# Eight convolution taps moved to ScalarE products and GpSimd sums, selection rounds moved behind step 4, weight loads in front of key stores

## The chip, the cores and the metric

The kernel runs on one core of one Trainium2 chip. The metric is the device time of one execution in microseconds. The time before is 736.61 us, the median of three runs (736.46 to 740.76).

## The reference, cut to what matters

One inference step of a two-layer decoder trunk. 528 prompt tokens (16 learned ones in front of 512) and 8 sample tokens go through both layers. Each layer does this, in fp32:

```python
q, k, v, ga, qi, wi, ki, ub, gb, uc, gc = project(h, pos, ...)      # one matrix of 1024 x 3624 columns
sc  = einsum('bqh,bqhs->bqs', w, relu(qi . ki))                      # indexer scores, 8 heads x 32
idx = top_k(sc, 132)                                                 # 132 keys of each prompt query (64 of each sample)
att = softmax(q . k_sel / 8) v_sel                                   # 8 heads x 64
pool = windows 2/4/8/16 of ub, mean minus token, 64x64 map per group
conv = silu(layer_norm(depthwise_causal_conv(uc, w, width=31) + bias))   # 256 channels, 31 taps
h = h + concat(att*silu(ga), pool*silu(gb), conv*silu(gc)) @ w_out
```

New k, v, indexer keys and the last rows of the pooling and convolution inputs are outputs too.

## The kernel before, in words

Each engine has one written-out order of instructions per layer, with semaphores between the engines (`sync_layer`, `pool_layer`, `scalar_layer`, `tensor_layer`, `vector_layer`). All weights of the input projection come in blocks (`LOADS`, numbers 0 to 29 in the order idx, cv, cg, k, q, v, ub, gb, gc, ga0, ga1), through a ring `W` of six slots. A block is not used as it is: ScalarE makes its rounded high part (`high`), and a second engine makes the rest, the scaled weight minus that high part. Blocks in `REST_ON_POOL` get the rest from GpSimd (`rest` in `pool_layer`, four instructions at line 865), and then ScalarE scales the block in place first, 2 or 4 copies, and makes the high part in one more; the others get it from VectorE (`rest` in `vector_layer`, line 1695) and ScalarE makes 2 or 4 copies in all. TensorE multiplies high by high, low by high and high by low (lines 1306 to 1308 and 1331 to 1333), 24 matmuls in a unit.

A layer runs through these stages:

- Indexer projection, then eight `conv` units (`CONV_ORDER`). Between chunks of them TensorE puts in "quads" of indexer dots (`QUADS_IN`, line 1378). ScalarE applies relu to them (`relu`), VectorE adds them up with weights into `bias` (`gather`).
- Fifteen units k, q, v, five tiles each (`KQ_ORDER`, `for n in range(3 * NT)` in `tensor_layer`). For each k and q tile ScalarE copies and squares (`kq_evac`), VectorE sums the squares (`kq_sum`), GpSimd scales, multiplies with the gain and rotates (`kq_tile`, lines 905 to 914), TensorE turns it (`kq_turn`, three units behind), ScalarE keeps it (`kq_keep`). VectorE runs the 31 taps of the convolution beside this (`tap`, `TAPS_K` and `TAPS_Q`, 2 instructions of 128x512 for a tap, accumulated in PSUM), and between tiles steps of the top-k selection (`between`). The DMA queue of SyncE stores keys (`k_store`) and loads blocks (`w_load`) in one order: k stores 0 and 1, blocks 14 to 17, k stores 2 to 4, the q row of the sample tokens, blocks 18 to 21.
- The attention loop, steps 0 to 44 (`for n in range(len(ITEMS) + PIPE)` on TensorE and ScalarE, one more on VectorE). Items are 5 tiles times 8 heads. Step n has scores of item n, the masked copy (`masked`, line 2023), exponential (line 1195), turned probabilities, and the weighing of V. `PLAN` puts the other units into the steps: ub in 0 to 3, mean in 4 and 5, gb (units ub 2 and 3) in 6, 7, 10 and 11, gc and ga behind them up to step 29, pool in 26 to 29, output units from 31. VectorE takes each unit out of PSUM (`take`), ScalarE makes its tanh (`gate_tanh`), VectorE multiplies in the step behind (`gate`). `page_scores` stand in steps 18 to 25.

The selection (`select`, lines 1784, 1789, 1791) finds the 132nd best score by rounds of 8: a round is one `max` and one `match_replace` over the tile's whole row (276, 404 or 532 columns for tiles 2, 3, 4), 17 rounds and a last mark, 35 steps a tile; tile 1 takes 7. Tile i has to be marked before item (i, 0), that is step 24 for tile 3 and 32 for tile 4. Before the loop VectorE runs tiles up to `EARLY_TO`; in the loop `late(n)` runs up to six steps while n < 5 and two of tile 4 in others, but for steps in `NO_ROUND`.

Of the kernel before, what the change touches and what calls it, by code (L numbers as in the profile page):

```python
# [84 lines left out]
REST_ON_POOL = [FIRST[G["k"]] + 2, FIRST[G["k"]] + 3, FIRST[G["q"]], FIRST[G["q"]] + 1, FIRST[G["v"]], FIRST[G["v"]] + 1] + list(range(FIRST[G["ub"]], FIRST[-1]))  # L85
# [13 lines left out]
def plan():  # L99
# [15 lines left out]
    for i in range(NT):  # L115
# [57 lines left out]
CONV_END, PD_END, LN_END = 2 * CONV_W + 12, 14, 7  # L173
# [56 lines left out]
def program(nc, a, o):  # L230
    ctx = ExitStack()
    with ctx:
# [328 lines left out]
        gate_s = stage("gate_ready")  # L561
        st_t, st_k = stage("state_turned"), stage("state_kept")
# [47 lines left out]
        def dot_bank(p):  # L610

            k = p % DOT_BANKS
            return A[:, k, :] if k < 4 else R[:, k - 2, :]

# [26 lines left out]
        def sync_layer(sp, l):  # L641
# [111 lines left out]
            for m in range(18, 22):  # L753
                w_load(m)
# [83 lines left out]
        def pool_layer(pool, l):  # L838
# [35 lines left out]
            def rotate(z, heads, hd, half, i, n, tab, tmp, s):  # L874
# [8 lines left out]
                s.did(pool.tensor_tensor(tb[:, :, 0:half], z[:, :, half:2 * half], sin[:, :, 0:half].broadcast_to([r, heads, half]), ALU.mult))  # L883
                s.did(pool.tensor_tensor(tb[:, :, half:2 * half], z[:, :, 0:half], sin[:, :, half:2 * half].broadcast_to([r, heads, half]), ALU.mult))
# [32 lines left out]
            rest(10)  # L917
            rest(11)
            rest(12)
            pool.wait_ge(*gam_s.at(32))  # L920
            for n in range(2 * NT):
                kq_tile(n)
                if n == 0:
                    rest(13)
                if n in (5, 6):
                    rest(11 + n)

            for m in range(20, 24):
                rest(m)
# [17 lines left out]

            for m in (24, 25):
                rest(m)
# [32 lines left out]
        def scalar_layer(act, l):  # L982
# [74 lines left out]

            def kq_evac(n):
# [36 lines left out]
            for n in range(10):  # L1095
# [8 lines left out]
                if n == 7:  # L1104
                    half_tanh(0)
# [1090 lines left out]
```

## Time and profile before

| | before |
|---|---|
| median of three runs | 736.61 us |
| the profiled execution, its own time | 738.43 us |
| its span | 737.1 us |
| TensorE clock, mean granted | 0.974 |
| busy: TensorE, VectorE, ScalarE, GpSimd | 93%, 71%, 46%, 42% |
| HBM read and written | 64.05 and 7.61 MB |

The span is the time from the first to the last instruction of the one profiled execution. Busy times are of instructions that compute; an engine that is not busy waits or issues. A TensorE matmul's end is modelled, so a TensorE that shows as busy can hold short gaps. The clock is given as a share of full speed; it has two levels, 2.4 and 1.2 GHz. L865 is line 865 of the kernel; line 1695 is a helper of VectorE, so it is told apart by its tiles.

### The profile page before, as it was taken

The page shows a single profiled execution, that of the slowest core. Times are in us where ns is not written, and L with a number is a line of the kernel's source. Part 1 is how long each engine was busy: PE and PEld are TensorE (multiplying, and loading weights), DVE is VectorE, ACT ScalarE, POOL GpSimd, SP SyncE. Part 2 cuts the span into 40 slices and gives each one's busy share as a digit, 9 for nine tenths or more (in the row PEclk, how much of TensorE's full clock was granted, in tenths as well). Part 3 has the DMA queues.
Part 4 walks back from the last instruction along what each step waited for, and adds up shares of the span by engine and source line. Part 5 has one row for each costly group of instructions (what it writes and reads, how often), then busy time and mean ns, then how long its engine had stood idle before and what let it go on. Part 6 is the DMA issues. An engine that isn't in the chain of part 4 may idle for free.

```text
span 737.1 us, 14658 instructions
## 1 busy us (share of the span) xinstructions
PE 688.2 (93%) x5314; PEld 576.1 (78%) x5314; DVE 521.5 (71%) x1312; ACT 342.5 (46%) x884; POOL 311.1 (42%) x463
## 2 busy tenths in 40 slices
PE   5999989799889989999999998978989898999998
PEld 5987868588787777768999686757878787777797
DVE  4358989899977876445733998999997795722232
ACT  5747536245946433333245762734484643332202
POOL 1403599963947600111250259997384861000000
PEclk9999999899989999999999999999998998999999
DMA  5460240314223525015016213131423164401302
GB/s 206 141 196 19 69 135 30 116 36 145 59 89 112 201 70 199 0 58 174 22 59 190 58 60 101 75 116 36 145 59 89 58 174 145 172 1 58 103 20 109
DMA packets 54984, 71.97 MB, mean 98 GB/s; under 512 B 12977, under 2 KB 30585, under 8 KB 54881
## 3 DMA queue, kind: packets, MB, share of 16 engines
q1 hardware_dynamic: 54802, 70.96, 30.0%
q8 instruction: 42, 0.69, 0.4%
q14 instruction: 29, 0.24, 0.1%
q10 hardware_dynamic: 111, 0.08, 0.0%
HBM read 64.05 MB, written 7.61 MB: 97 GB/s over the span
## 4 chain that ended last, share of the span: by engine, by line
PE 43%; DVE 21%; POOL 14%; ACT 10%; DMA 5%; issue 4%; SPq 2%; DVEq 0%; POOLq 0%; ACTq 0%
PE R L1347 16%; DVE bias L1791 5%; DVE small L1789 4%; PE R L1331 4%; PE R L1332 3%; PE R L1333 3%; POOL small L907 3%; ACT W_r L986 3%; ACT W L986 3%; PE R L1490 3%; DVE W_r L1695 3%; POOL kz L911 3%; PE A L1519 2%; PE A L1277 2%; POOL kz L909 2%
## 5 line engine op out<-in xcount | busy, mean ns | idle before, releaser
L1331 PE MATMUL R<-x_hi,W_r 128*128 128x268 f32 x448 | 138.6, 309 | 5.9 <-DVE cc L1695 1.8
L865 POOL TENSOR_TENSOR W_r<-W,W_r 128x256 fp32r<-128x256 f32 x128 | 92.1, 751 | 114.7 <-ACT W_r L986 114.0
L1333 PE MATMUL R<-x_hi,W_r 128*128 128x268 f32 x448 | 132.4, 295 | 0.0
L1332 PE MATMUL R<-x_lo,W_r 128*128 128x268 f32 x448 | 132.2, 295 | 0.0
L1347 PE MATMUL R<-yT,W 128*128 128x268 f32 (+2 forms) x768 | 124.2, 318 | 0.0
L1347 PEld LDWEIGHTS R<-yT,W 128*128 128x128 f32 x768 | 106.9, 190 | 15.8 <-issue 7.1
L1306 PE MATMUL R<-W_r,x_hi 128*128 128x512 f32 (+2 forms) x252 | 98.8, 392 | 15.1 <-DVE W_r L1695 11.5
L1331 PEld LDWEIGHTS R<-x_hi,W_r 128*128 128x128 f32 x448 | 88.6, 198 | 22.0 <-issue 10.6
L1307 PE MATMUL R<-W_r,x_hi 128*128 128x512 f32 (+2 forms) x252 | 95.6, 379 | 0.0
L1308 PE MATMUL R<-W_r,x_lo 128*128 128x512 f32 (+2 forms) x252 | 95.2, 378 | 0.0
L1332 PEld LDWEIGHTS R<-x_lo,W_r 128*128 128x128 f32 x448 | 88.9, 198 | 0.0
L1333 PEld LDWEIGHTS R<-x_hi,W_r 128*128 128x128 f32 x448 | 88.6, 198 | 0.0
L1193 ACT ACTIVATE pm<-zi,small 128x16 f32<-128x16 f32 x64 | 19.4, 304 | 141.5 <-PE A L1277 123.4
L1695 DVE SCALAR_TENSOR_TENSOR A<-uext,params,A 128x512 f32<-128x512 f32 x116 | 77.9, 743 | 0.0
L1306 PEld LDWEIGHTS R<-W_r,x_hi 128*128 128x128 f32 (+1 forms) x252 | 47.6, 189 | 28.5 <-DVE W_r L1695 15.0
L968 POOL TENSOR_TENSOR KV<-KV,ubx 128x256 f32<-128x256 f32 x64 | 50.1, 816 | 40.0 <-DMA KV<-in_cache_k 20.6
L1791 DVE MATCH_REPLACE8 bias<-small,bias 128x276 f32<-128x276 f32 (+3 forms) x106 | 58.0, 549 | 0.0
L1789 DVE MAX8 small<-bias 128x8 f32<-128x276 f32 (+3 forms) x106 | 57.3, 558 | 0.9
L977 POOL TENSOR_TENSOR row<-row,bufB 128x268 f32<-128x268 f32 (+2 forms) x21 | 11.9, 567 | 101.8 <-ACT bufB L1172 101.8
L1308 PEld LDWEIGHTS R<-W_r,x_lo 128*128 128x128 f32 (+1 forms) x252 | 47.7, 189 | 8.9
L1307 PEld LDWEIGHTS R<-W_r,x_hi 128*128 128x128 f32 (+1 forms) x252 | 47.8, 190 | 7.5
L986 ACT ACTIVATE W<-W,params 128x256 f32<-128x256 f32 (+1 forms) x104 | 49.9, 548 | 0.0
(277 smaller groups left out, 1300.4 us busy)
## 6 DMA issues: line engine op xcount, KB each, us to landing
W<-in_w_in SPq DMA_DIRECT2D x52, 512.0 KB, 4.8
KV<-in_cache_k SPq DMA_DIRECT2D x32, 256.0 KB, 2.9
W<-in_w_out SPq DMA_DIRECT2D x8, 1024.0 KB, 7.5
KV<-in_cache_v SPq DMA_DIRECT2D x32, 256.0 KB, 3.4
ubx<-qkv_rows SPq DMA_DIRECT2D x16, 256.0 KB, 3.4
out_new_k_prompt<-kz SPq DMA_DIRECT2D x8, 256.0 KB, 2.0
out_new_v_prompt<-V SPq DMA_DIRECT2D x8, 256.0 KB
out_y_prompt<-W SPq DMA_DIRECT2D x8, 256.0 KB
```

The lines of the kernel that those rows point to most:

```text
L865: done = pool.tensor_tensor(w_raw(m, W_r)[part], w_raw(m)[part], w_high(m, W_r)[part].bitcast(F32), ALU.subtract)
L986: return act.activation(out, in_, ACT.Copy, scale=scale)
L1306: pe.matmul(out, x_hi[:, kc, rows], hi, start=(kc == 0), stop=False)
L1307: pe.matmul(out, x_hi[:, kc, rows], lo, start=False, stop=False)
L1308: m = pe.matmul(out, x_lo[:, kc, rows], hi, start=False, stop=(kc == KC - 1))
L1331: pe.matmul(out, hi[:, cols], x_hi[:, kc, toks], start=(kc == 0), stop=False)
L1332: pe.matmul(out, hi[:, cols], x_lo[:, kc, toks], start=False, stop=False)
L1333: m = pe.matmul(out, lo[:, cols], x_hi[:, kc, toks], start=False, stop=(kc == KC - 1))
L1347: m = pe.matmul(R[:, k, 0:hi - lo], W[:, slot(x), kc % 4, 128 * (u[1] % 4):128 * (u[1] % 4) + 128], yT[:, kc, lo:hi], start=(kc == 0), sto ...
L1695: return dve.scalar_tensor_tensor(out=out, in0=a0, scalar=s, in1=a1, op0=op0, op1=op1)
L1789: tk_s.did(dve.max(best, field))
L1791: tk_s.did(dve.match_replace(field, best, field, GONE))
```

## The change

Eight taps (numbers 23 to 30) are taken from VectorE. ScalarE multiplies the shifted input with the tap's weight into one of four buffers in `bufA` and `bufB` (`products`), GpSimd adds it to `cc` (`add_product`), 16 of each for two channel halves. They stand in ScalarE's order behind q and v tiles (`PRODUCTS_BEHIND`), in GpSimd's behind the last tile, 4 before blocks 20 and 21 and 12 behind. The column means wait for the last addition. The quads of indexer dots come one chunk of units earlier. Rests of blocks 8 and 9 go from VectorE to GpSimd, those of 13, 16 and 17 from GpSimd to VectorE. GpSimd's rotation makes its swapped product in one instruction, not two. SyncE's order is k store 0, blocks 14 to 17, k stores 1 to 4, blocks 18 to 21, the q row. Turns of the last three q tiles come one unit later. High block 22 moves to step 0, 23 to 1, 24 to 2, 25 to 3. Before the loop tile 2 is finished, tile 3 gets 12 steps and tile 4 none; in the loop every step from 4 on outside `NO_ROUND` has three steps, of tile 3 first and then of tile 4.

```diff
-REST_ON_POOL = [FIRST[G["k"]] + 2, FIRST[G["k"]] + 3, FIRST[G["q"]], FIRST[G["q"]] + 1, FIRST[G["v"]], FIRST[G["v"]] + 1] + list(range(FIRST[G["ub"]], FIRST[-1]))
+REST_ON_POOL = list(range(FIRST[G["k"]], FIRST[G["q"]] + 1)) + list(range(FIRST[G["ub"]], FIRST[-1]))
-QUADS_IN = {("conv", 1, 0): {7: 0}, ("conv", 0, 1): {3: 1, 7: 2}, ("conv", 1, 1): {4: 3}, ("conv", 2, 0): {1: 4, 6: 5},
-            ("conv", 2, 1): {3: 6}, ("conv", 3, 0): {1: 7, 6: 8}, ("conv", 3, 1): {3: 9}}
+QUADS_IN = {("conv", 1, 0): {3: 0, 7: 1}, ("conv", 0, 1): {3: 2, 7: 3}, ("conv", 1, 1): {4: 4}, ("conv", 2, 0): {1: 5, 6: 6},
+            ("conv", 2, 1): {3: 7}, ("conv", 3, 0): {1: 8, 6: 9}}
+TURN_BEHIND = {3: 0, 4: 1, 5: 2, 6: 3, 7: 4, 8: 5, 9: 6, 11: 7, 12: 8, 13: 9}
-HIGH_AT = {1: 22, 2: 23, 3: 24, 4: 25, 7: 26, 8: 27, 13: 28, 14: 29}
-TAPS_K, TAPS_Q = (3, 3, 3, 3, 3), (3, 3, 3, 3, 4)
+HIGH_AT = {0: 22, 1: 23, 2: 24, 3: 25, 7: 26, 8: 27, 13: 28, 14: 29}
+TAPS_K, TAPS_Q = (3, 3, 3, 2, 2), (2, 2, 2, 2, 2)
+TAPS_D = sum(TAPS_K + TAPS_Q)
+ADDED = [(j, c) for j in range(TAPS_D, CONV_W) for c in range(2)]
+PRODUCTS_BEHIND = {6: 1, 7: 1, 8: 1, 9: 1, 12: 3, 13: 3, 14: 3, 15: 3}
 NO_ROUND = (9, 10, 12, 16, 18)
-EARLY_TO, EARLY_REST = {1: 2 * LOW_ROUNDS + 3, 2: 32, 3: 28, 4: 6}, 5
+EARLY_TO, LATE_FROM = {1: 2 * LOW_ROUNDS + 3, 2: 2 * ROUNDS + 1, 3: 12}, 4
...
-            for n in range(2):
-                k_store(n)
+            k_store(0)
             for m in range(14, 18):
                 w_load(m)
-            for n in range(2, NT):
+            for n in range(1, NT):
                 k_store(n)
+            for m in range(18, 22):
+                w_load(m)
...
-            rest(10)
-            rest(11)
-            rest(12)
+            for m in range(8, 13):
+                rest(m)
...
+            def add_product(k):
+                c = ADDED[k][1]
+                if k == 0:
+                    pool.wait_ge(*conv_s.at(2 * TAPS_D))
+                pool.wait_ge(*prod_s.at(k + 1))
+                if k >= 2:
+                    pool.wait_ge(*cadd_s.at(k - 1))
+                cadd_s.did(pool.tensor_tensor(cc[:, c, N_META:NTOK], cc[:, c, N_META:NTOK], product_at(k), ALU.add))
+            for k in range(4):
+                add_product(k)
+            rest(20)
+            rest(21)
+            for k in range(4, len(ADDED)):
+                add_product(k)
+            rest(22)
+            rest(23)
...
+            def products(n):
+                for _ in range(PRODUCTS_BEHIND.get(n, 0)):
+                    k = next(made)
+                    j, c = ADDED[k]
+                    if k < 4:
+                        act.wait_ge(*cv_s.at(4))
+                    else:
+                        act.wait_ge(*cadd_s.at(k - 3))
+                    prod_s.did(copy(product_at(k), uext[:, c, N_META + j:NTOK + j], prm[:, 16 + CONV_W * c + j:17 + CONV_W * c + j]))
...
             def late(n):
-                if n < EARLY_REST:
-                    select(2)
-                    select(3)
-                if n not in NO_ROUND:
-                    select(4)
-                    if n < EARLY_REST:
-                        select(2)
-                        select(3)
-                    select(4)
+                if n >= LATE_FROM and n not in NO_ROUND:
+                    for _ in range(3):
+                        select(3 if steps_of[3] <= 2 * ROUNDS else 4)
```

## Rows read from the trace of the kernel before

**Rows 1.** The page: busy us and share of each engine.
```profile
PE 688.2 (93%) x5314; PEld 576.1 (78%) x5314; DVE 521.5 (71%) x1312; ACT 342.5 (46%) x884; POOL 311.1 (42%) x463
```

**Rows 2.** Windows: PE, PEld, DVE, ACT, POOL busy (instructions), PEclk, DMA share, GB/s.
```profile
74.60:172.30 97.70, 90.73 (x796) 72.72 (x794) 92.69 (x202) 45.09 (x86) 76.65 (x104) 0.95 0.26 82
187.00:272.20 85.20, 77.34 (x580) 67.27 (x582) 70.18 (x185) 46.59 (x144) 51.64 (x66) 0.96 0.33 107
427.80:525.00 97.20, 87.19 (x795) 69.26 (x796) 93.43 (x200) 45.09 (x86) 76.50 (x104) 1.00 0.25 83
540.00:630.00 90.00, 81.03 (x582) 70.68 (x584) 69.14 (x185) 46.73 (x145) 51.86 (x66) 0.91 0.32 102
```

**Rows 3.** Waits of TensorE, 74.6 to 172.3: total us, times, longest.
```profile
PE R L1306 <- DVE W_r L1695: 5.4, 3, 2.5
```

**Rows 4.** Timeline of SyncE's queue: start us, us, what.
```profile
100.93 2.74 SPq L662 DMA_DIRECT2D W<-in_w_in  x4
...
134.95 2.00 SPq L662 DMA_DIRECT2D W<-in_w_in  x4
```

**Rows 5.** Timeline of ScalarE: start us, us, what [idle before].
```profile
138.83 2.71 ACT L986 ACTIVATE W_r<-W,params 128x512 fp32r<-128x512 f32 x4 [9.14 <-DMA W<-in_w_in]
...
182.39 1.69 ACT L986 ACTIVATE W<-W,params 128x256 f32<-128x256 f32 x4
...
185.37 1.69 ACT L986 ACTIVATE W<-W,params 128x256 f32<-128x256 f32 x4
```

**Rows 6.** Timeline of GpSimd.
```profile
99.89 0.25 POOL L905 TENSOR_SCALAR small<-small 128x8 f32<-128x8 f32 x1
...
106.09 0.24 POOL L905 TENSOR_SCALAR small<-small 128x8 f32<-128x8 f32 x1
...
157.17 0.47 POOL L914 TENSOR_TENSOR kz<-rot_tmp 128x128 f32<-128x128 f32 x1
...
188.00 2.14 POOL L936 TENSOR_TENSOR bufA<-ubx 128x542 f32<-128x542 f32 x2
```

**Rows 7.** Timeline of VectorE.
```profile
95.27 4.02 DVE L1695 SCALAR_TENSOR_TENSOR A<-uext,params,A 128x512 f32<-128x512 f32 x6
...
106.29 2.76 DVE L1695 SCALAR_TENSOR_TENSOR W_r<-W,params,W_r 128x512 fp32r<-128x512 f32 x4 [1.91 <-ACT W_r L986]
...
139.59 4.92 DVE L1695 SCALAR_TENSOR_TENSOR W_r<-W,params,W_r 128x512 fp32r<-128x512 f32 x4 [1.97 <-ACT W_r L986]
...
168.97 0.58 DVE L1789 MAX8 small<-bias 128x8 f32<-128x404 f32 x1
...
170.26 0.58 DVE L1789 MAX8 small<-bias 128x8 f32<-128x404 f32 x1
...
187.04 0.70 DVE L1789 MAX8 small<-bias 128x8 f32<-128x532 f32 x1
...
218.65 0.71 DVE L1789 MAX8 small<-bias 128x8 f32<-128x532 f32 x1
...
220.20 0.72 DVE L1789 MAX8 small<-bias 128x8 f32<-128x532 f32 x1
```

**Rows 8.** Windows of line 1789 alone: DVE busy (instructions), PEclk, DMA share, GB/s.
```profile
187.00:272.20 85.20, 7.01 (x10) 0.96 0.33 107
```

**Rows 9.** Windows of line 1791 alone; each replacement counts two instructions, its load too.
```profile
187.00:272.20 85.20, 7.75 (x20) 0.96 0.33 107
```

**Rows 10.** Waits of VectorE, 187.0 to 272.2: total us, times, longest.
```profile
DVE yT L1695 <- ACT gt L1155: 5.6, 7, 1.5
```

**Rows 11.** The gates of VectorE: ns minimum, median, maximum.
```profile
L1695 DVE SCALAR_TENSOR_TENSOR yT<-gt,yT x32: 430/439/2615, 194.2 to 636.7; 128x268 f32<-128x268 f32 x32
```

**Rows 12.** Timeline of TensorE.
```profile
132.81 0.39 PE L1308 MATMUL R<-W_r,x_lo 128*128 128x512 f32 x1
133.04 0.39 PE L1306 MATMUL R<-W_r,x_hi 128*128 128x512 f32 x1
...
172.29 0.22 PE L1490 MATMUL R<-kT,qT 64*16 64x16 f32 x4
```

More of the change, by code:

```diff
@@ L922, in pool_layer @@
                 kq_tile(n)
[L923 to L928, printed above, removed]
+            def add_product(k):
[14 more added lines that the diff above has]
+            rest(23)
+            for m in (24, 25):
                 rest(m)
@@ L1056, in scalar_layer @@
             idx_keep(4)
+            made = iter(range(len(ADDED)))
+            def products(n):
[7 more added lines that the diff above has]
+                    prod_s.did(copy(product_at(k), uext[:, c, N_META + j:NTOK + j], prm[:, 16 + CONV_W * c + j:17 + CONV_W * c + j]))
             def kq_evac(n):
@@ L1097, in scalar_layer @@
                     relu(p)
-                if n in (0, 1):
-                    high(6 + n)
-                if n in (4, 5):
+                if n in (0, 2):
+                    high(6 + n // 2)
+                if n in (4, 5, 6, 7):
                     high(4 + n)
-                if n in (6, 7):
-                    high(4 + n)
-                if n == 7:
+                if n == 8:
                     half_tanh(0)
@@ L1114, in scalar_layer @@
                     high(13)
-                if n >= 3:
-                    kq_keep(n - 3)
+                if n in TURN_BEHIND:
+                    kq_keep(TURN_BEHIND[n])
             for n in range(NT, 2 * NT):
-                if n in (5, 6):
-                    scale_block(11 + n)
+                if n in (6, 7):
+                    high(10 + n)
                 if n == 9:
@@ L1123, in scalar_layer @@
                 kq_evac(n)
-                if n in (5, 6):
-                    high_block(11 + n)
-                kq_keep(n - 3)
+                kq_keep(TURN_BEHIND[n])
+                products(n)
             for n, i in enumerate(KQ_ORDER):
@@ L1148, in scalar_layer @@
                         kik_s.did(copy(qpage[part, :, 2 * (j % 2) + j // 2, :], qi_rep[part, j // 2::2, :]))
+                products(2 * NT + n)
             def gate_tanh(g):
@@ L1180, in scalar_layer @@
             new_state(conv_new, CONV_STATE, 1)
+            products(3 * NT)
             for n in range(len(ITEMS) + PIPE):
@@ L1763, in gather, with gather_four @@
                 last[i, lo] = acc_s.n
+            def gather_four(quad):
+                for p in range(4 * quad, 4 * quad + 4):
+                    gather(p)
             steps_of, mark, slot_of = {1: 0, 2: 0, 3: 0, 4: 0}, {}, {1: 3, 2: 0, 3: 1, 4: 2}
@@ L1825, in vector_layer @@
                 _, m, h = u
-                if u == ("conv", 1, 1):
-                    rest(7)
-                for quad in QUADS_IN.get(u, {}).values():
-                    for p in range(4 * quad, 4 * quad + 4):
-                        gather(p)
+                quads = QUADS_IN.get(u, {})
+                for kc in quads:
+                    if kc < KC - 1:
+                        gather_four(quads[kc])
                 wait_unit(dve, u)
@@ L1836, in vector_layer @@
                     evD.did(dve.tensor_tensor(bufB[:, m - 2, tok(h)], src, row[:, tok(h)], ALU.mult))
+                if u == ("conv", 1, 0):
+                    rest(6)
                 if u == ("conv", 0, 1):
-                    rest(6)
-                if u == ("conv", 2, 1):
-                    rest(8)
-                if u == ("conv", 3, 0):
-                    rest(9)
+                    rest(7)
+                if KC - 1 in quads:
+                    gather_four(quads[KC - 1])
                 if m >= 2:
-                    between(1)
+                    between(1 if u == ("conv", 2, 0) else 2)
             conv_in(0)
@@ L1848, in vector_layer @@
             for n in range(2 * NT):
-                for _ in range((TAPS_K + TAPS_Q)[n]):
+                for x in range((TAPS_K + TAPS_Q)[n]):
                     tap(j)
                     j += 1
-                if n % NT == NT - 1:
-                    rest(14 if n < NT else 18)
-                    rest(15 if n < NT else 19)
+                    if n % NT == NT - 1 and x < 2:
+                        rest((14 if n < NT else 18) + x)
+                if n == 1:
+                    rest(13)
+                if n in (6, 7):
+                    rest(10 + n)
                 kq_sum(n)
                 between(2)
-            assert j == CONV_W and acc_s.n == ACC_END
+            assert j == TAPS_D and acc_s.n == ACC_END
             dve.wait_ge(*st_k.at(2))
@@ L1882, in vector_layer @@
                 for i in EARLY_TO:
-                    if steps_of[i] < EARLY_TO[i] and (i < 4 or steps_of[2] == EARLY_TO[2]):
+                    if steps_of[i] < EARLY_TO[i]:
                         select(i)
```

36 lines of the change are left out of this document (19 added, 17 removed).

## The prediction

> **What bounds the kernel now.** I read the busy shares first: TensorE is busy 93% of the span, VectorE 71% [rows 1]. So the change can give back TensorE's waits, its half-clock stretches, and no more. Next I cut each layer in two by windows [rows 2]. Stage A is the k, q and v projections (74.6 to 172.3, in layer 2 427.8 to 525.0). TensorE idles there 97.7 - 90.7 = 7.0 us in layer 1, where the clock of 0.95 costs about 0.05 x 97.7 = 4.9 more, and 97.2 - 87.2 = 10.0 us in layer 2 at clock 1.00. Stage B is steps 4 to 28 of the attention loop, from VectorE's first selection of step 4 to its last copy of step 28 (187.0 to 272.2 and 540.0 to 630.0). There TensorE idles 7.9 and 9.0 us, and VectorE is busy 70.2 and 69.1.
>
> The waits say who is late in A: 5.4 of the 7.0 us are for rests made by VectorE [rows 3]. Behind them stand weight loads: four are issued at 100.93 and four at 134.95 [rows 4], each time after key stores and the q row, which wait for GpSimd's tiles; ScalarE stood 9.14 us for the second lot [rows 5]. GpSimd's tile chain is the second pace: one tile each 6.20 us (99.89 to 106.09), the last ended at 157.6 [rows 6], with three rests in between. VectorE has no slack in A either: 92.7 busy of 97.7.
>
> **Stage A, part by part.** Taps: 8 of 31 leave VectorE, 16 instructions at 0.67 us (six in 4.02) [rows 7], so -10.7 us a layer. Rests: VectorE loses two (blocks 8, 9, before A) and gains three in A (13, 16, 17), each two instructions of 0.69; GpSimd the reverse. The four instructions for blocks 18 and 19 took 4.92 where 2.76 is undisturbed pace: both engines read SBUF at the time [rows 7].
>
> Loads: blocks 14 to 17 now wait for one key store less, so they go out when the last k unit frees a slot (about 95.5 to 99), 5 us earlier. Blocks 18 to 21 no longer stand behind the q row: they go out in the last q unit, near 124, against 134.95. Sums: a load takes 4 us to land, ScalarE's two copies 1.3, VectorE's two 1.4; block 18 is ready at about 130, the v unit asks for it at 131. So both stalls go. What is late next? GpSimd starts tile 0 some 2 us earlier (82 against 84.5: the gathers end one quad sooner, so the last block is scaled sooner), and runs ten tiles at 6.05 (one small rotate instruction less), with no rest between: done at 142.5, 15 us earlier. TensorE paces its units at 24 x 0.23 = 5.5 us [rows 12], plus a turn, and asks for the last tile at 150. No wait. The rests in front of tile 0 (8 to 12, 2.8 each) lie beside the gathers.
>
> So A shrinks by 7.0 + 4.9 = 11.9, and starts 1.5 earlier: first scores at 159 instead of 172.3 [rows 12]. Bounds: if the waits are only moved, 2 us; if all of it holds, 14.4.
>
> **The seam.** Now sixteen additions on GpSimd and sixteen products on ScalarE come. No row of before has such an addition; the nearest is the window sum of 542 columns, two in 2.14, so 1.04 each [rows 6]. Four are made at once after the last tile; rest 21 then waits for ScalarE behind the fourth v unit and ends at 158.7; twelve more end at 171.2. The mean that needs them comes at step 4, TensorE's 159 + 4 x 3.1 = 171.4, so nothing is lost. But ScalarE waits in order: its last product follows the twelfth addition, 167.8, and everything behind stands in its queue, first the exponentials. It then does a high block in each of steps 0 to 3, one step per 2.98 us [rows 5]; item 3's exponential ends at 167.8 + 3 x 2.98 + 0.3 = 177.0, and VectorE's scores of item 5 wait for it. So VectorE begins the selections of step 4 at 177.2, against 187.0: a lead of 9.8 us, not of 13 or more. VectorE was through with its earlier rounds at 153: it idles for most of 24 us. That idle time is the price of holding rounds until step 4. Bounds of the lead: 2 and 14.
>
> **Stage B, the sum that decides.** In steps 4 to 28 before there are 10 maxima, 10 replacements and one mark, 7.0 + 7.8 and some 0.4, 15.2 us in all [rows 8, 9]. The new plan brings tile 3 to 12 steps and tile 4 to none before the loop, so 23 + 35 = 58 remain, three a step in the 20 steps outside the exempt list. A pair on 404 columns takes 1.29 (168.97 to 170.26), on 532 columns 1.55 (218.65 to 220.20) [rows 7]: 23 x 0.65 + 34 x 0.78 + 0.4 = 41.9 us. VectorE's floor for B is 70.2 - 15.2 + 41.9 = 96.9 us, in layer 2 69.1 - 15.2 + 41.9 = 95.8. Stage B took 85.2 and 90.0. VectorE becomes the bound in it, even without one wait. Its waits for TensorE and for page products vanish, as those run ahead. Those for ScalarE's gate tanh (5.6 us in seven places [rows 10]) stay in part: the copy in, tanh, gate chain stands alone in odd steps (about 0.5 each), and once behind two long tanhs (1.5). I keep 3.5. B becomes 100.4 and 99.3.
>
> Layer 1: 177.2 + 100.4 = 277.6 against 272.2, +5.4. Layer 2: lead the same, 530.2 + 99.3 = 629.5 against 630.0, -0.5. Behind step 28 nothing is selected, and the output units on TensorE set the pace as before. Sum +4.9. The profiled execution took 738.4 (span 737.1), so 743.3; on the median of 736.6 that is **741.5 us**, 0.7% longer.
>
> What GpSimd's reads do to VectorE: the gate, which reads two tiles of SBUF, took 0.43 to 2.6 us [rows 11], while a maximum of step 4, at 187.04 beside GpSimd's work, took the same 0.70 as a quiet one [rows 7]. So I put no surcharge on the selections, and on the three more rests in A up to 3 us, which GpSimd's 8 us to spare hide. The Trainium skill, SBUF — State Buffer, section "Who interferes with whom", says that a VectorE instruction with two SBUF inputs contends with a GpSimd instruction that reads SBUF and one with a single such input does not. By that rule, the trace agrees; and by it the new additions are a cost for taps and gates that run beside them, none for rounds.
>
> **Rivals.**
> (a) TensorE still bounds B, because the extra rounds fit in VectorE's gaps. For: VectorE shows 15 and 21 us idle there [rows 2]. Against: the rounds add 26.7. Then the lead of 9.8 survives twice: 717.
> (b) Half way: gate waits vanish and the lead is 13: 4.9 - 2 x 3.2 - 2 x 3.5 = -8.5, so 728.
> (c) Slower: TensorE's clock. TensorE has some 77 us of work in B, which becomes 100 long, so 23 us of waits a layer instead of 8. Before, B with 7.9 of idle ran at a clock of 0.96, with 9.0 at 0.91 [rows 2]. If it falls to about 0.8, a 24-matmul unit in a half-clock stretch takes 6.2 instead of 3.1 us, and with its turns and weighings it is longer than VectorE's step of 4 us and decides there. It decides from the point at which a unit meets the slow level in a step with work besides. Some three such stretches a layer, 1.3 us each: +8, so 749.5. The Trainium skill, TensorE: Matmul & The Clock Gate, section "HAM oscillation", tells of such waits throttling a kernel again and again. By that section this rival would be the rule. In the trace it is open: layer 1's waits of A go with a clock of 0.95, layer 2's larger ones with 1.00 [rows 2].
> (d) The new order in A only moves the stall (ScalarE's products in front of v copies, GpSimd's tiles behind five rests), the lead is 4: 4.9 + 2 x 5.8, so 753.
>
> **How the numbers follow.** Forecast 0.45, (a) 0.12, (b) 0.11, (c) 0.20, (d) 0.12. One per cent, 7.4 us, is about what a measurement of this kernel can tell from no change. Faster: (a), (b) without its part above 729, 0.21. Slower: (c), (d), and the upper edge of the forecast, 0.35. Within 1%: 0.44. The forecast's own range, a lead of 2.5 us more or less in each layer and gate waits of 0 to 5 a layer, is 730 to 748. The range for 8 in 10 leaves out (a) and the end of (d): 725 to 756.
>
> **What would show it.** Right: first scores of layer 1 near 159 and no wait of TensorE over 1 us in A; four loads out before 125; VectorE idle from 153 to 177 but for a few copies; 58 selections between its steps 4 and 28 and VectorE over 93% busy there; B near 100 us in both layers; in B TensorE waiting 20 us and more, most of it for VectorE. Wrong: B under 92 (then (a)), first scores after 165 (then (d)), a clock under 0.85 in B with TensorE busy through (then (c)), or the additions over 1.3 us each.

## The result, and the profile after

The changed kernel takes 760.2 us (median of four), the kernel before 737.0 in the same comparison: 1.0297 times, 95% interval 1.0254 to 1.0340. The profiled execution took 759.1 us, with a span of 757.5. The forecast for this execution was 743.3, so 15.8 us are missing.

The page of the changed kernel, busy us and share of each engine (before: [rows 1]):

```profile
PE 697.3 (92%) x5314; PEld 588.6 (78%) x5314; DVE 507.7 (67%) x1284; ACT 362.6 (48%) x914; POOL 348.8 (46%) x457
```

VectorE has 14 us less to do, and the kernel is 3% longer. So time must be lost where its work went, not by its amount. The windows of the changed kernel, in the manner of [rows 2]: stage A of layer 1, the seam to the first selection of step 4, stage B of both layers (from that selection to the last copy of step 28), and steps 20 to 28 of both layers:

```profile
74.60:159.20 84.60, 84.60 (x793) 68.89 (x791) 74.46 (x157) 46.65 (x90) 74.66 (x87) 1.00 0.30 95
159.20:178.90 19.70, 15.07 (x117) 13.71 (x116) 2.64 (x19) 16.23 (x35) 19.70 (x20) 1.00 0.45 130
178.90:283.00 104.10, 84.78 (x580) 74.40 (x582) 92.64 (x238) 45.77 (x143) 52.60 (x65) 0.87 0.27 83
545.60:649.40 103.80, 84.83 (x582) 74.33 (x582) 90.20 (x238) 45.96 (x143) 52.94 (x65) 0.85 0.25 83
232.20:278.70 46.50, 33.67 (x219) 28.61 (x219) 43.51 (x99) 12.37 (x41) 16.50 (x20) 0.85 0.39 126
600.00:645.00 45.00, 32.86 (x217) 27.62 (x216) 42.54 (x98) 13.20 (x42) 16.60 (x20) 0.85 0.39 130
```

and steps 20 to 28 of the kernel before:

```profile
235.30:268.00 32.70, 29.65 (x230) 24.92 (x229) 26.14 (x62) 12.50 (x43) 16.04 (x21) 1.00 0.51 178
591.00:625.80 34.80, 31.47 (x225) 26.70 (x224) 25.42 (x63) 12.36 (x41) 15.27 (x20) 0.90 0.52 167
```

Stage A is all that the change wants: TensorE is busy in 84.60 of 84.60 us at clock 1.00, in place of 90.73 of 97.70 at 0.95. In the seam VectorE works for 2.64 of 19.70 us. Stage B is 104 us long in both layers. The worst of it are steps 20 to 28: the plan before had no selection there, the new one has 25 (58 less the 33 of steps 4 to 19; one of them stands behind the copy that ends the window). VectorE's busy time grows by 17 us and the steps by 13.8 and 10.2.

What VectorE waits for in the two stages B (total us, times, longest; three lines of layer 1, then of layer 2; before: [rows 10]):

```profile
DVE yT L1726 <- ACT gt L1184: 4.3, 7, 1.0
DVE yT L1925 <- PE R L1363: 3.6, 2, 2.4
...
DVE zi L2054 <- ACT rel L1225: 0.6, 2, 0.4
...
DVE yT L1726 <- ACT gt L1184: 5.8, 7, 2.4
DVE yT L1925 <- PE R L1363: 4.6, 2, 3.8
...
DVE zi L2054 <- ACT rel L1225: 0.7, 1, 0.7
```

The first line is the tanh of a product that VectorE wrote itself, the second a unit of TensorE, the third an exponential. (A wait of 2.8 us for an exponential ends where each window begins. It belongs to the seam.)

The waits for TensorE have two sources. TensorE could start these units only when VectorE had freed their banks, and then it made them at half clock, wholly or in part. The windows of two units of 24 matmuls in layer 2:

```profile
560.61:566.14 5.53, 5.53 (x24) 5.53 (x25) 2.00 (x9) 2.01 (x8) 5.44 (x6) 0.50 0.04 11
567.63:570.86 3.23, 3.23 (x27) 3.10 (x25) 2.93 (x6) 0.33 (x2) 1.34 (x2) 1.00 0.10 14
```

The first took 5.53 us at clock 0.50, the second 3.23 at 1.00, and behind the first VectorE stood idle for 3.8 us.

TensorE in its turn waits for VectorE's copies. Its timeline in step 22 (start, us, what, idle before it):

```profile
249.37 0.59 PE L1361 MATMUL R<-x_hi,W_r 128*128 128x268 f32 x1 [4.74 <-DVE yT L1925]
```

The table below is used for all runs. It gives the time of VectorE's first masked score copy in each layer, and how long loop steps 0 to 4, 4 to 20 and 20 to 28 took, from such copy to such copy, in the profiled execution. The ratio is against the kernel before, run beside it. The profiled executions of e1 (739.8 us) and f3 (759.6) were slower than most of these kernels' runs, so small differences in their steps count for nothing.

| kernel | median | ratio (95%) | layer 1: start, 0-4, 4-20, 20-28 | layer 2 |
|---|---|---|---|---|
| before | 737.0 | | 175.3, 11.5, 48.4, 32.8 | 528.4, 11.5, 51.1, 34.8 |
| changed | 760.2 | 1.030 (1.025-1.034) | 159.5, 16.3, 56.4, 46.5 | 526.2, 16.3, 57.5, 45.0 |
| e1 rounds as before | 734.7 | 0.991 (0.987-0.994) | 164.1, 23.1, 51.5, 31.8 | 520.6, 24.0, 47.7, 33.7 |
| e2 before, new rounds | 770.5 | 1.042 (1.038-1.046) | 171.3, 12.7, 54.2, 45.5 | 546.1, 12.7, 54.2, 45.4 |
| e3 25 selections left out | 734.1 | 0.993 (0.990-0.996) | 160.5, 16.3, 57.6, 33.6 | 517.5, 16.3, 58.1, 35.1 |
| e4 packed | 766.6 | 1.037 (1.033-1.041) | 159.7, 16.3, 73.1, 33.5 | 530.5, 16.3, 72.3, 33.5 |
| f1 filled | 744.4 | 1.010 (1.006-1.013) | 159.3, 30.5, 49.9, 33.9 | 523.1, 28.3, 50.1, 32.3 |
| f2 rounds behind | 762.9 | 1.036 (1.032-1.041) | 160.9, 16.3, 59.4, 44.3 | 528.5, 16.3, 59.8, 45.2 |
| f3 filled, behind | 754.9 | 1.020 (1.012-1.028) | 160.0, 30.2, 55.3, 33.6 | 529.4, 27.9, 56.7, 31.7 |
| f4 taps back | 756.7 | 1.026 (1.022-1.030) | 169.7, 12.7, 51.7, 45.4 | 535.4, 12.7, 51.8, 45.2 |
| g1 filled, mark at 8 | 734.6 | 0.994 (0.991-0.997) | 161.7, 23.1, 49.6, 31.9 | 514.1, 23.1, 51.2, 32.2 |
| g2 old rounds, one mark at 8 | 741.6 | 1.001 (0.997-1.006) | 164.0, 24.3, 50.4, 34.2 | 527.4, 20.7, 48.0, 34.7 |
| g3 taps back, old rounds | 736.1 | 1.000 (0.997-1.003) | 173.7, 11.9, 48.4, 33.5 | 529.5, 11.9, 48.4, 35.1 |
| g4 tiny scalar | 768.1 | 1.040 (1.034-1.046) | 158.8, 25.7, 53.1, 45.4 | 533.4, 25.7, 53.6, 45.3 |
| h1 scores again | 756.6 | 1.025 (1.021-1.029) | 160.0, 16.3, 57.7, 46.1 | 525.8, 16.3, 56.0, 47.3 |
| h2 old rounds, both marks at 8 | 728.9 | 0.987 (0.983-0.991) | 163.8, 13.5, 53.4, 32.1 | 520.3, 12.8, 48.3, 35.8 |
| h3 four taps, filled | 734.9 | 0.997 (0.994-1.000) | 165.7, 18.6, 51.3, 31.7 | 519.5, 18.6, 50.0, 34.4 |
| h4 even fill | 733.2 | 0.987 (0.978-0.996) | 160.2, 18.4, 51.8, 34.0 | 516.2, 17.6, 52.4, 33.1 |
| i1 fewer early | 734.2 | 0.994 (0.991-0.996) | 162.9, 18.8, 52.5, 32.3 | 515.4, 18.8, 52.5, 34.4 |

### The profile page after: what moved, and what is told of

It is laid out like the page before. It is cut to its first block, busy times and chain, and to the rows that moved or that the text cites. A ratio compares the mean times of both kernels' runs of the same rounds, so it can differ in the third digit from the quotient of the medians.

```text
span 757.5 us, 14682 instructions
## 1 busy us (share of the span) xinstructions
PE 697.3 (92%) x5314; PEld 588.6 (78%) x5314; DVE 507.7 (67%) x1284; ACT 362.6 (48%) x914; POOL 348.8 (46%) x457
## 4 chain that ended last, share of the span: by engine, by line
PE 51%; POOL 19%; DVE 16%; ACT 7%; issue 7%; DMA 1%; SPq 0%; POOLq 0%; ACTq 0%; DVEq 0%
PE R L1377 16%; PE R L1361 5%; POOL small L917 5%; PE R L1362 4%; PE R L1363 4%; POOL kz L921 4%; DVE small L1824 3%; POOL kz L919 3%; DVE bias L1826 3%; PE R L1520 2%; ACT W L1005 2%; DVE kz L2011 2%; PE R L1336 2%; DVE yT L1726 2%; PE A L1549 2%
## 5 line engine op out<-in xcount | busy, mean ns | idle before, releaser
L1361 PE MATMUL R<-x_hi,W_r 128*128 128x268 f32 x448 | 144.3, 322 | 22.3 <-DVE yT L1925 16.7
L1362 PE MATMUL R<-x_lo,W_r 128*128 128x268 f32 x448 | 137.1, 306 | 0.0
L1363 PE MATMUL R<-x_hi,W_r 128*128 128x268 f32 x448 | 137.1, 306 | 0.0
L1377 PE MATMUL R<-yT,W 128*128 128x268 f32 (+2 forms) x768 | 125.9, 321 | 0.0
L1361 PEld LDWEIGHTS R<-x_hi,W_r 128*128 128x128 f32 x448 | 93.9, 210 | 38.8 <-DVE yT L1925 20.1
L1377 PEld LDWEIGHTS R<-yT,W 128*128 128x128 f32 x768 | 108.6, 193 | 15.8 <-issue 7.1
L874 POOL TENSOR_TENSOR W_r<-W,W_r 128x256 fp32r<-128x256 f32 x120 | 84.2, 737 | 65.1 <-ACT W_r L1005 65.1
L1336 PE MATMUL R<-W_r,x_hi 128*128 128x512 f32 (+2 forms) x252 | 97.0, 385 | 2.9 <-DVE W_r L408 1.9
L1337 PE MATMUL R<-W_r,x_hi 128*128 128x512 f32 (+2 forms) x252 | 94.4, 375 | 0.0
L1362 PEld LDWEIGHTS R<-x_lo,W_r 128*128 128x128 f32 x448 | 94.1, 210 | 0.0
L1363 PEld LDWEIGHTS R<-x_hi,W_r 128*128 128x128 f32 x448 | 93.6, 209 | 0.0
L987 POOL TENSOR_TENSOR KV<-KV,ubx 128x256 f32<-128x256 f32 x64 | 52.6, 854 | 59.6 <-DMA KV<-in_cache_k 39.2
L996 POOL TENSOR_TENSOR row<-row,bufB 128x268 f32<-128x268 f32 (+2 forms) x21 | 11.9, 568 | 107.3 <-ACT bufB L1201 107.3
L1336 PEld LDWEIGHTS R<-W_r,x_hi 128*128 128x128 f32 (+1 forms) x252 | 47.0, 187 | 13.6 <-DVE W_r L1726 2.9
L1726 DVE SCALAR_TENSOR_TENSOR A<-uext,params,A 128x512 f32<-128x512 f32 x84 | 57.2, 745 | 0.0
L1520 PE MATMUL R<-kT,qT 64*16 64x16 f32 (+4 forms) x160 | 37.6, 435 | 11.8 <-DVE small L2054 11.8
```

The source lines that it names most:

```text
L874: done = pool.tensor_tensor(w_raw(m, W_r)[part], w_raw(m)[part], w_high(m, W_r)[part].bitcast(F32), ALU.subtract)
L1336: pe.matmul(out, x_hi[:, kc, rows], hi, start=(kc == 0), stop=False)
L1337: pe.matmul(out, x_hi[:, kc, rows], lo, start=False, stop=False)
L1361: pe.matmul(out, hi[:, cols], x_hi[:, kc, toks], start=(kc == 0), stop=False)
L1362: pe.matmul(out, hi[:, cols], x_lo[:, kc, toks], start=False, stop=False)
L1363: m = pe.matmul(out, lo[:, cols], x_hi[:, kc, toks], start=False, stop=(kc == KC - 1))
```

## The experiments

### What the rounds cost, and where

**e1**, the changed kernel with the plan of rounds of before:

```diff
-EARLY_TO, LATE_FROM = {..., 2: 2 * ROUNDS + 1, 3: 12}, 4
+EARLY_TO, EARLY_REST = {..., 2: 32, 3: 28, 4: 6}, 5
...
             def late(n):
+                (the body of before)
```

> The changed kernel (760.2 us) with the selection plan of the kernel before: tile 3 gets 28 steps and tile 4 six before the loop, up to six steps in each of loop steps 0 to 4, two of tile 4 behind them, none from step 20 on. Taps on ScalarE and GpSimd, loads and rests stay as changed. Theory P (place): the loss is made in loop steps 20 to 28, where 27 selection steps were added to a VectorE that had no room (46.5 and 45.0 us there against 32.7 and 34.8). Then these 24 us go, the 19 selection steps more ahead of the loop are 11 us of which 7.5 are hidden, and the kernel comes to 726 to 742 us. Theory S (sum, that of the prediction): only VectorE's whole load in the stage of steps 4 to 28 counts, so the stage goes back from 107 to the 85 and 90 us of before: 716 to 725. Theory T (the moved taps, the additions and their queue are the loss): the time stays over 752.

734.7: the plan of rounds costs 25 us by the medians and 29 by the ratios, and without it the change is 0.9% faster than before. The range of P holds, but not its whole picture: steps 20 to 28 are back, while steps 0 to 4 take 23 and 24 us in place of 16. That is taken up below. T falls.

**e2**, the opposite exchange on the kernel before:

> The kernel before (737 us) with the changed selection plan alone: 12 steps of tile 3 ahead of the loop, nothing in loop steps 0 to 3, three in each other step outside the exempt ones. Theory P: steps 20 to 28 become as long as in the changed kernel, and the lead that the new stage A gives is not there: 760 to 775 us. Theory S: 737 plus 15 and 9 us for VectorE's bound, less some for the emptier stretch ahead: 752 to 761. Theory T: under 745, the plan is harmless.

770.5, as P had it. Steps 20 to 28 are as long as in the changed kernel (45.5 and 45.4), with none of the other edits.

**e3**, the changed kernel without the selections of steps 20 to 28:

```diff
-                        select(3 if steps_of[3] <= 2 * ROUNDS else 4)
+                        i = 3 if steps_of[3] <= 2 * ROUNDS else 4
+                        if n < 20:
+                            select(i)
+                        elif steps_of[i] <= 2 * ROUNDS:
+                            steps_of[i] += 1
```

> The changed kernel without the 27 selection steps of loop steps 20 to 28, all of tile 4 (left out: tile 4's best keys are not all found, so its output is another). It gives the price of those instructions where they stand. Theory P: 24 us less, 733 to 739, as the whole surplus of steps 20 to 28 over the kernel before is theirs. Theory S: VectorE bounds the whole stage, so all 2 x 27 x 0.73 = 39 us come back: 719 to 725. Theory C (TensorE's half-clock stretches, started by waits elsewhere): under 10 us less, over 750.

734.1, 26 less; P again, and C is out. The expectation counts 27 selections a layer, but there were 25, so it is 0.52 us for each of the 50 left out. That is less than the 0.70 us that one takes on 532 columns. In steps 20 to 28 VectorE worked 16.7 and 15.0 us less, and the steps were 12.9 and 9.9 us shorter. So there the selections had filled 3.8 and 5.2 us of waits.

**e4**, all 58 in steps 4 to 19:

```diff
-                if n >= LATE_FROM and n not in NO_ROUND:
-                    for _ in range(3):
+                if LATE_FROM <= n < 20 and n not in NO_ROUND:
+                    for _ in range(6 if n < 7 else 5):
```

> The changed kernel with all 58 selection steps of the loop in steps 4 to 19 (six in steps 4 to 6, five in the eight others outside the exempt ones), none from step 20 on. The same instructions in the same stage. Theory S: the sum is the same, so is the time: 757 to 763. Theory P: steps 20 to 28 get their 24 us back, steps 4 to 19 have 11 us of idle VectorE a layer for 20 us more work, which costs 8 to 10 a layer: 750 to 756. Theory C: more and longer waits of TensorE in steps 4 to 19, at a lower clock: over 765.

766.6, and P misses by 10. Its time is C's, but its mechanism isn't, as far as VectorE's waits tell: those for TensorE's units are 2.9 us in layer 1 and 3.5 in layer 2, in the changed kernel 3.6 and 4.6. The windows of this run, steps 4 to 20 of layer 1:

```profile
175.96:249.11 73.15, 53.78 (x342) 47.06 (x341) 61.51 (x167) 35.59 (x106) 37.99 (x49) 0.78 0.14 39
```

and of the changed kernel, the same steps:

```profile
175.83:232.21 56.38, 46.90 (x326) 41.79 (x326) 45.23 (x130) 35.35 (x106) 39.17 (x49) 0.88 0.18 49
```

VectorE was busy 61.51 - 45.23 = 16.3 us more, and the steps are 16.8 us longer. It stands idle 11.6 us in the one, 11.2 in the other (2.8 us of each are the seam's last exponential): 25 more selections filled none of its gaps. So both P and S were half of it. In steps 4 to 20 a selection costs its whole time, and VectorE's waits come on top of the work. In steps 20 to 28 it costs two thirds to three quarters of it (e3).

**h1**, TensorE's clock on the path or not:

```diff
-                m = pe.matmul(R[0:r, k, 0:min(w, 512)], lhs, kT[...], start=True, stop=True)
+                for _ in range(4 if 20 <= n < 28 else 1):
+                    m = pe.matmul(R[0:r, k, 0:min(w, 512)], lhs, kT[...], start=True, stop=True)
```

> The changed kernel, and in loop steps 20 to 27 TensorE makes each score matmul four times over (same operands, same result), some 2 us of work for each pair of steps, in the stretch in which it waits 3 to 5 us for VectorE's copies. Theory C (TensorE's half-clock stretches are on the path in steps 20 to 28): its granted clock there rises from 0.77 to 0.93 to over 0.95 and these steps take 3 us less in each layer: 752 to 756. Theory D (VectorE's own work is the time there, 22.6 of 23.9 and 20.9 of 22.6 us busy): the clock may rise, the time stays: 758 to 763.

The windows of this run, steps 20 to 28 of the two layers:

```profile
233.90:279.96 46.06, 42.57 (x267) 34.10 (x267) 43.09 (x99) 12.33 (x41) 16.54 (x20) 0.93 0.38 126
598.15:645.47 47.32, 42.47 (x270) 34.29 (x269) 43.23 (x99) 12.34 (x41) 16.12 (x20) 0.93 0.36 123
```

TensorE is busy 9 us more, its clock is 0.93 in place of 0.85, and the steps take 46.1 and 47.3 us, before it 46.5 and 45.0. The whole kernel came out at 756.6, between D's range and C's, with an interval that overlaps the changed kernel's, and not by these steps. TensorE had more work in this run, but VectorE was busy 43.1 of the 46.1 us, so that work didn't set the pace. The clock is a consequence there, not a cause.

In steps 4 to 12, where it is 0.76 to 0.88, no run tried it. But the trace of the changed kernel shows it where VectorE waits: the units that VectorE waited for ran at half clock, wholly or in part. In layer 1 one of them took 1.6 us more than at full clock (194.32 to 199.10), and a wait of 1.2 us (until 187.18) stood behind matmuls at half clock that had lost more than that. In layer 2 these are 2.3 us (the unit from 560.61) and 0.8. An estimate from these rows is that the half clock made 2.8 and 3.1 us of VectorE's idle time in B.

### The order within a step, and the moved taps

**f2** takes `late(n)` from behind `gate` to the end of the step, behind `take`:

> The changed kernel with its own plan of rounds, but each step's three selections stand at the end of the step, behind VectorE's copies out of PSUM, not in front of them. Nothing is added or removed. Theory O (order: 16.7 us of TensorE's waits and part of VectorE's 11 us idle a layer exist because the copies stand behind rounds): 8 us less a layer, 740 to 748. Theory D (VectorE's sum is the time and its order is of no account): 756 to 762.

762.9, a little over D's range, so O's gain isn't there. But the run isn't a clean test of it. VectorE's waits for the tanh fell from 4.3 to 2.2 us, and two of its instructions grew. Its timeline in this run:

```profile
193.91 7.15 DVE L1726 SCALAR_TENSOR_TENSOR bufA<-bufA,cst,ubx 64x513 f32<-64x513 f32 x2
```

and GpSimd's:

```profile
195.03 5.49 POOL L874 TENSOR_TENSOR W_r<-W,W_r 128x256 fp32r<-128x256 f32 x8
```

These two take 1.40 us elsewhere. They read two tiles of SBUF, and the change of order had put them beside eight rests of GpSimd.

**f4**, all 31 taps on VectorE, `PRODUCTS_BEHIND` empty, no additions:

> The changed kernel with all 31 taps on VectorE again, no products on ScalarE, no additions on GpSimd; rounds, loads, rests and quads as changed. Theory Q (the move pays nothing: VectorE is idle for 7.5 us ahead of the loop and 14 in steps 0 to 3 anyway, and the additions and products hold back the mean and the exponentials by 4 to 5 us a layer): 16 instructions of 0.67 are back, 10.7 us, 3.2 of them late, 4.8 us of seam go: 755 to 759. Theory V (the move brings the lead): VectorE enters the loop 10 us later and everything behind it too: 770 to 780.

756.7, Q's number, though not by Q's parts: the first masked copy of layer 1 comes 10.2 us later, as V said, but steps 0 to 4 and 4 to 20 take 3.6 and 4.7 us less. With the new plan of rounds, moving the taps is worth nothing (3 us less with the taps back, and the intervals overlap).

**g3** has the taps back and the old rounds, so loads, rests, quads and turns alone:

> The changed kernel with all taps on VectorE and the selection plan of the kernel before: what is left of the change is the order of loads, rests, quads and turns. No additions on GpSimd, so its mark in step 1 to 4 is not held. Theory A (loads and rests give 5.6 us of the 15.8 by which the first scores come earlier, the taps 10.2, and the new rounds lose it all): 5 to 6 us less a layer than before, 724 to 729. Theory N (the loads' gain is taken back in the loop, as VectorE is full): 734 to 740.

736.1, no difference from before. The first copies come 1.6 us earlier here, where f4 had them 5.6 earlier: the old plan has 19 more selections ahead of the loop. N's number holds, but most of the gain is taken back ahead of the loop, not in it.

### One scalar instruction beside GpSimd's chain

**f1** puts rounds where VectorE is idle:

```diff
-EARLY_TO, LATE_FROM = {..., 3: 12}, 4
+EARLY_TO, LATE_FROM = {..., 3: 24}, 4
...
-                if n >= LATE_FROM and n not in NO_ROUND:
-                    for _ in range(3):
+                if n < 4 or n < 20 and n not in NO_ROUND:
+                    for _ in range(6 if n < 4 else 2):
```

> The changed kernel with its rounds where VectorE stood idle: tile 3 gets 24 selection steps ahead of the loop in place of 12 (7.5 us were idle there), each of loop steps 0 to 3 gets six (14 of 16.6 us were idle), and only 22 of the 58 stay in steps 4 to 19, two in each outside the exempt ones. Theory D (in steps 4 to 28 VectorE's own work is the time, each selection step costs 0.5 to 0.6 us wherever it stands in it, none where VectorE was idle): 36 x 0.55 less 2 to 3 us a layer, so 722 to 730. Theory T (the lead is lost to the additions and ScalarE's products, whatever the rounds): 735 to 745.

**f3** is f1 with the order of f2:

> Both: rounds in the idle stretch as in the run with 24 steps ahead of the loop and six in each of steps 0 to 3, and each step's selections behind its copies. Theory O: 8 to 12 us below the run with the rounds filled in alone, 712 to 720. Theory D: equal to it within 3 us.

744.4 and 754.9. The first has T's number, for another reason than T's, the second neither number. Steps 20 to 28 are short again, and steps 0 to 4 take 28 to 30 us. VectorE's timeline of f1:

```profile
166.15 12.69 DVE L1819 TENSOR_SCALAR bias<-bias 128x404 f32<-128x404 f32 x1
```

and GpSimd's timeline of the same run:

```profile
165.72 2.55 POOL L940 TENSOR_TENSOR cc<-cc,bufB 128x512 f32<-128x512 f32 x2
...
170.67 2.49 POOL L940 TENSOR_TENSOR cc<-cc,bufB 128x512 f32<-128x512 f32 x2
173.12 5.50 POOL L874 TENSOR_TENSOR W_r<-W,W_r 128x256 fp32r<-128x256 f32 x8
```

The mark of tile 3, one scalar instruction on 404 columns (the expectations of g1 and g4 say 412) that took 0.35 us in the kernel before, took 12.69: from its start to the end of a chain in which GpSimd had no gap. The run e1 has the same: there it is the mark of tile 2, 11.66 and 11.72 us.

**g4** prices it alone, in the changed kernel:

```diff
+                if n == 2:
+                    t = m8[:, slot_of[1], :]
+                    tk_s.did(dve.tensor_scalar(t, t, 1.0, None, ALU.mult))
```

> The changed kernel plus one scalar multiplication by 1.0 on VectorE, in place, on 8 columns of SBUF, in loop step 2 of each layer, beside GpSimd's additions and the rests behind them. It prices the wait for itself: a quiet one of this size takes under 0.1 us. Theory L: it takes as long as GpSimd has instructions back to back (up to 10 us), whatever its size, copies out of PSUM and the masked scores stand behind it, and the kernel is 8 to 20 us longer, 768 to 780. Theory W (the stall grows with the columns; 412 took 12 us): under 0.5 us, and the time stays at 757 to 763.

768.1. VectorE's timeline of this run:

```profile
172.55 11.30 DVE L1837 TENSOR_SCALAR small<-small 128x8 f32<-128x8 f32 x1
```

and GpSimd's:

```profile
171.62 1.27 POOL L940 TENSOR_TENSOR cc<-cc,bufB 128x512 f32<-128x512 f32 x1
172.84 2.11 POOL L874 TENSOR_TENSOR W_r<-W,W_r 128x256 fp32r<-128x256 f32 x3
...
182.41 1.41 POOL L874 TENSOR_TENSOR W_r<-W,W_r 128x256 fp32r<-128x256 f32 x2
```

Eight columns, 11.3 us, to the end of the chain: theory L. The columns are of no account. The Trainium skill, SBUF — State Buffer, section "Who interferes with whom", has such a scalar instruction and GpSimd take turns at a port pair, where the one that comes second is blocked until the first has finished. By that, the wait would be the rest of one addition, at most 1.3 us. The trace shows that it lasted over the sixteen rests behind the addition too, so the measurement decides: here a waiting VectorE did not get in between instructions that follow each other without a gap.

It is not always so. The mark of tile 2 in the changed kernel, and what GpSimd did beside it:

```profile
149.65 1.22 DVE L1819 TENSOR_SCALAR bias<-bias 128x276 f32<-128x276 f32 x1
...
149.39 2.63 POOL L940 TENSOR_TENSOR cc<-cc,bufB 128x512 f32<-128x512 f32 x2
151.99 2.80 POOL L874 TENSOR_TENSOR W_r<-W,W_r 128x256 fp32r<-128x256 f32 x4
```

When the mark started, GpSimd had 5.1 us of instructions without a gap still to do, and the mark took 1.22: it was done just after the first of the two additions, as that rule of the Trainium skill has it. What sets the two cases apart, no run shows.

**g1** is f1 with the mark of tile 3 at step 8, behind the chain:

```diff
-                        select(3 if steps_of[3] <= 2 * ROUNDS else 4)
+                        select(3 if steps_of[3] < 2 * ROUNDS or n >= 8 and steps_of[3] == 2 * ROUNDS else 4)
```

> The kernel with the rounds filled in (24 steps of tile 3 ahead of the loop, six selection steps in each of loop steps 0 to 3, two behind; 744 us), but tile 3's mark, one scalar instruction on 412 columns that took 12.69 and 10.46 us in step 1 of its two layers, waits until step 8; tile 4's rounds take its place. Theory L (a scalar instruction on SBUF does not get its turn while GpSimd runs its additions and rests without a gap, and only that held the loop back): steps 0 to 3 take 17 to 19 us instead of 30.5 and 28.3, the rest is as it was: 718 to 724. Theory D2 (the rounds themselves crowd steps 0 to 3): the time stays over 735.

734.6, between both theories: 10 us came back, of the 23 that the marks of the two layers had taken. Steps 0 to 4 still take 23.1 us.

**g2** is e1 with the mark of tile 3 held back:

> The changed kernel with the selection plan of the kernel before (734.7 us), and tile 3's mark held back to step 8 in the same way. Theory L: 11.7 us of the 23 of steps 0 to 3 go in each layer, some of it needed by VectorE's rounds anyway: 714 to 722. Theory D2: over 730.

741.6, no gain; by the ratios it is 1% slower than e1, and no row says why. The mark that was held back was the wrong one: tile 2's stood in GpSimd's chain, and took 11.67 us again (8.75 in layer 2). **h2** holds back both:

```diff
+                    if steps_of[2] < 2 * ROUNDS:
                         select(2)
+                    if steps_of[3] < 2 * ROUNDS:
                         select(3)
...
+                if n == 8:
+                    select(2)
+                    select(3)
```

> The changed kernel with the selection plan of the kernel before (734.7 us), the marks of tiles 2 and 3 held back to step 8, out of GpSimd's chain of additions and rests. In that kernel the mark of tile 2 took 11.7 us in each layer. Theory L (that stall holds TensorE up by its whole length less what ScalarE needs anyway): steps 0 to 3 take 17 to 20 us instead of 23.1 and 24.0: 722 to 730. Theory D2 (the rounds crowd these steps so much that the stall's time is needed anyway): 731 to 737.

728.9, in L's range, 1.3% faster than before and the lowest median of all. Its two marks, from VectorE's timeline of this run:

```profile
191.90 0.57 DVE L1819 TENSOR_SCALAR bias<-bias 128x276 f32<-128x276 f32 x2
```

Steps 0 to 4 take 13.5 and 12.8 us, where L said 17 to 20.

### Can more be had?

**h3** moves four taps, not eight (`TAPS_K, TAPS_Q = (3, 3, 3, 3, 3), (3, 3, 2, 2, 2)`, products 1, 1, 1, 1, 2, 2), on top of g1:

> The kernel with rounds filled in and tile 3's mark at step 8 (734.6 us), but only taps 27 to 30 moved: eight products and eight additions in place of sixteen, VectorE has eight tap instructions of 0.67 us more ahead of the loop. Theory Q (the additions and products make the seam late: steps 0 to 8 take 33.8 us there, 21.6 before): the loop starts 5 us later, steps 0 to 8 take 7 us less, 729 to 733. Theory V (each tap off VectorE pays, as VectorE is the bound everywhere): 5 us more in each layer, 742 to 747.

**h4** spreads g1's rounds by where VectorE waits:

> The kernel with rounds filled in and tile 3's mark at step 8 (734.6 us) with another spread of the same rounds: six in steps 0 and 1 and five more in step 1 behind VectorE's copies, where it then stood idle for 4.6 us waiting for ScalarE, three in steps 2 and 3, three in step 4. Theory E (place within the steps decides): steps 0 to 3 take 19 to 20 us instead of 23.1, 727 to 731. Theory D2 (VectorE's sum decides): 733 to 737.

**i1** is h2 with `3: 24, 4: 2` in `EARLY_TO`:

> The kernel with the selection plan of before and both marks at step 8 (728.9 us), with four steps less of tile 3 and four less of tile 4 ahead of the loop. They go to steps 1 to 4 (tile 3) and 19 to 22 (tile 4). Theory E (a selection step is free where VectorE would wait): the loop starts 4.3 us earlier, two or three steps of tile 4 cost 0.5 us each behind step 19: 722 to 726. Theory D (VectorE's sum from stage A to step 28 is the time): 728 to 732.

h3 came to 734.9: start 4 and 5 us later, steps 0 to 8 shorter by about as much, neither theory's number. h4 has steps 0 to 4 in 18.4 and 17.6 us, a little under what E said, and came to D2's 733.2, with a wide interval; a gain over g1 isn't shown. i1 came to 734.2, over both ranges and slower than h2. Its loop started 0.9 and 4.9 us earlier and lost 5.3 and 6.0 in steps 0 to 4. From 159 to 200 VectorE waited 6.6 us for exponentials (3.6 in h2), but less for TensorE (2.2 for 4.8), so where i1 loses isn't shown. My reading of all three is that time given to VectorE ahead of step 3 isn't lead, since ScalarE's exponentials, behind its products, come when they come. No run takes that apart.

## Why the prediction was wrong

- **TensorE's waits in A go: right.** First scores at 159.13 (forecast 159), no wait of TensorE over 1 us in A, loads at 124.37 (near 124), GpSimd's last tile from 141 on (forecast to end at 142.5, it ended at 146.8; rest 21 still ended at 158.7, as forecast).
- **The seam: mechanism right, an addition mis-sized.** VectorE was to begin step 4's selections 18.2 us after the first scores and began after 19.8. The sixteen additions take 1.29 each, not 1.04 (the row that this was taken from, two in 2.14, gives 1.07), so ScalarE's last product came at 168.70 for 167.8, the mean at 173.86 for 171.4. The exponential that VectorE waits for came at 178.26.
- **"In layer 2 the lead is the same": wrong.** It was 8.1 us in layer 1 (187.0 - 178.9) and 5.2 in layer 2. A's forecast gain had 4.9 us of clock in it; in layer 2 TensorE idled 3 us more but the clock was already 1.00 [rows 2], so there was none of it to win back. By TensorE's first scores, A of layer 1 gained 13.2 us, A of layer 2 10.0.
- **"VectorE becomes the bound in B": right, and e1, e2 and e3 show it.** The 58 selections are there, at 39.8 and 39.5 us for 41.9. But VectorE was busy 89 and 87% of B, where the prediction asked for over 93%.
- **"Its waits vanish but for 3.5 us": the step that failed.** VectorE stood idle 11.5 and 13.6 us in B. 4.3 and 5.8 of that are waits for the tanh, 4.1 and 4.6 waits for TensorE, which were to be nothing, 0.6 and 0.7 for exponentials, and the rest pieces of less than 0.3 us. The forecast took work and waits for things that replace each other: a late VectorE should find its answers ready. The tanh answers VectorE's own product, so it is late with it; a unit of TensorE waits for a bank that VectorE frees and then runs in part at half clock. In steps 4 to 20 e4 shows that 25 more selections leave the waits as they were; only in steps 20 to 28 did they fill some (e3). The waits were 8.0 and 10.1 us too low. B is 104.1 and 103.8 for 100.4 and 99.3, and that the miss isn't larger is luck: the floor was to be 96.9 and 95.8, and the work measured 92.6 and 90.2.
- The sum over the forecast: lead 1.7 + 4.6, B 3.7 + 4.5, so 14.5; the tail behind step 28 gives 1.0 more, and 0.3 lie around the span. That is the 15.8.
- **The rivals.** (a) and (b) fall. (c) forecast 749.5 and a clock near 0.8, and is right in part. The clock did fall, to 0.87 and 0.85. In steps 20 to 28 h1 gives most of it back and they are no shorter, so it isn't the cause there. In steps 4 to 12 VectorE waited for units at half clock, by the estimate at h1 2.8 and 3.1 us, which is 5.9 of the 8.2 us by which B missed. No run took the half clock away there, so its price stays an estimate. (d) falls: the stall of A went.
- **"I put no surcharge on the selections": right**, maxima and replacements took 0.56 to 0.72 beside the additions. But the prediction carried the one-input rule over to all VectorE instructions with one SBUF input. The Trainium skill, SBUF — State Buffer, section "Who interferes with whom", excepts scalar instructions that use two ports. By its pace a mark is one: from 276 to 532 columns it took 0.15 us more (0.28 to 0.43), a maximum 0.28 more (0.42 to 0.70). In the changed kernel the longest mark took 1.22 us, so this cost the forecast nothing; it did cost e1, f1, f3 and g2.

## What to carry to other kernels

Before work is moved into a stage where an engine sends something and waits for what comes back, don't take for granted that the new work fills its waits. In steps 4 to 20 25 more selections filled none of them, in steps 20 to 28 a quarter to a third of their time went into them. Moving selections out of a stretch in which VectorE then stood idle (21.5 of the 24 us from 153 to 177) into one where it was four fifths busy cost 25 to 29 us; the taps' move was worth 7 to 9 us only when the old plan of rounds was kept and both marks kept clear (728.9 against 736.1). And look at what stands beside a new unbroken chain on GpSimd: a scalar instruction on SBUF can wait for all of it. And where an engine waits for a unit of TensorE, look at the clock at which that unit was made.

## What was not expected of the hardware

- A scalar instruction of VectorE from SBUF to SBUF, on 8, 276 or 404 columns, took 8.8 to 12.7 us beside 9 to 13 us of GpSimd instructions without a gap, in ten places of five kernels (e1, f1, f3, g2 and g4, two layers each), and ended with them. Beside 5.1 us of such instructions the mark of tile 2 took 1.22 us in the changed kernel. Maxima, replacements and copies out of PSUM at the same time took their usual 0.4 to 0.7.
- Instructions of VectorE with two inputs in SBUF can be held in the same way: a gate took 2.48 us in place of 0.44 in the changed kernel (4.11 in g4), two pool differences 7.15 in place of 1.40 in f2, each beside eight rests and until these were done. It is not always so: the gate at 219.76 of the changed kernel took 0.62 with 5.7 us of GpSimd's instructions still to come.
- A unit of 24 matmuls took 5.5 us at clock 0.50 and 3.2 at 1.00. Ahead of the slow one TensorE had made 20 matmuls of one column in 2.0 us, and had then waited 0.7 us for VectorE.
- An addition of 128x512 on GpSimd with two SBUF inputs takes 1.29 us, a subtraction of 128x256 0.69 (5.50 for eight).
